# Final RMSNorm of a transformer trunk: squares of three token blocks summed on GpSimd, last block in two groups of 256 tokens

### Which function is being tuned?

```python
up = causal_dwconv(h @ w_up, ffn_conv_w, ffn_conv_b)          # 1024 -> 2 * 2816
ug, uv = split(up, 2)
x = x + g2 * ((silu(ug) * uv) @ w_down)                       # 2816 -> 1024; x is "x2" below
out = x * rsqrt(mean(x * x, axis=-1) + EPS) * final_g         # final RMSNorm, float32
```

### What does the change do?

The squares of blocks 0, 1 and 2 are made and added up by POOL in float32 (two operations per tile, one for m = 0), and PE does one matmul with ones per block. Block 3 becomes two groups of 256 tokens, t = 3 and t = 4, each with eight tiles of 22 matmuls of 256 columns; for these ACT squares and PE sums per tile as before, at 256 columns. All scalings are DVE's. The norms of blocks 0 and 1 stand one tile earlier in DVE's order. SP loads block 3's x2 after block 0's stores instead of after block 1's.

```diff
-DTILE = [(m, t) for m in range(8) for t in range(2)] + [(m, t) for t in (2, 3) for m in range(8)]
-FIN = {18: [(0, m) for m in range(4)], 19: ..., 20: [(1, m) for m in range(4)], 21: ..., 27: [(2, m) for m in range(4)], 28: ...}
+TOK = [(0, 512), (512, 512), (1024, 512), (1536, 256), (1792, 256)]
+DTILE = [(m, t) for m in range(8) for t in range(2)] + [(m, t) for t in (2, 3, 4) for m in range(8)]
+FIN = {17: [(0, m) for m in range(4)], 18: ..., 19: [(1, m) for m in range(4)], 20: ...,
+       28: [(2, m) for m in range(4)], 29: ..., 34: [(3, m) for m in range(4)], 35: ...}
...
 sp_program
-        for t in range(4):
-            if t == 2:
+        for t in range(5):
+            for m in range(8):
+                e.wait_ge("fin_dve", 8 * t + m + 1)
+                h.dma_start(out=outT[m * 128:(m + 1) * 128, tok(t)], in_=x2t(t, m)).then_inc(sem["ov%d" % t], 16)
+            if t == 0:
                 e.wait_ge("ov0", 128)
                 load_x2(3)
...
 pool_program
-        for i in range(2):
-            e.wait_ge("fin_act", i + 1)
-            e.wait_ge("rstd", 8)
-            h.tensor_tensor(x2b[3][:, 2 + 3 * i, :], x2b[3][:, 2 + 3 * i, :], rstd2[1][:], ALU.mult).then_inc(sem["fin_pool"], 1)
+        for d in range(24):
+            m, t = DTILE[d]
+            x2, total = x2t(t, m), fsum[t % 2]
+            e.wait_ge("dn_dve", d + 1)
+            if m == 0:
+                if t == 2:
+                    e.wait_ge("dn_sq", 30)
+                h.tensor_tensor(total[:], x2, x2, ALU.mult).then_inc(sem["dn_sq"], 1)
+                n += 1
+            else:
+                e.wait_ge("dn_sq", n)
+                h.tensor_tensor(fsq[:], x2, x2, ALU.mult).then_inc(sem["dn_sq"], 1)
+                e.wait_ge("dn_sq", n + 1)
...
+                h.tensor_tensor(total[:] if m < 7 else fsb[t % 2][:], total[:], fsq[:], ALU.add).then_inc(sem["dn_sq"], 1)
+                n += 2
...
 pe_program
+        def stats3(t):
+            e.wait_ge("dn_sq", (29, 30, 45)[t])
+            h.matmul(bank(4 + t), ones_bf[:], fsb[t % 2][:], start=True, stop=True).then_inc(sem["st3_mm"], 1)
...
-                mm = h.matmul(bank(d % 4), wd[m][:, kc, :], gbuf[kc][:, cols(t)], start=kc == 0, stop=kc == NFC - 1)
+                mm = h.matmul(bank(d % 4, TOK[t][1]), wd[m][:, kc, :], gbuf[kc][:, tok(t)], start=kc == 0, stop=kc == NFC - 1)
...
-        for d in range(4, 32):
+        for d in range(4, ND):
             down_part(d, 0, NFC)
-            for q in range(0 if d == 4 else d - 2, d - 1):
-                stats(8 + q)
-        stats(38)
-        stats(39)
+            if d in (16, 17):
+                stats3(d - 16)
+            elif d == 26:
+                stats3(2)
+            if d >= 26:
+                stats(d - 18)
+        stats(22)
+        stats(23)
...
 act_program
-        for d in range(32):
+        for t in range(2):
+            e.wait_ge("st3_mm", t + 1)
+            make_rstd(4 + t, 4 + t)
+        for d in range(24, ND):
             m, t = DTILE[d]
             e.wait_ge("dn_dve", d + 1)
-            square(8 + d, x2b[t][:, m, :])
...
+            square(d - 16, x2t(t, m))
+            if d == 27:
+                e.wait_ge("st3_mm", 3)
                 make_rstd(6, 6)
-        for m in (2, 5):
-            h.activation(x2b[3][:, m, :], x2b[3][:, m, :], AF.Copy, scale=p_nfg[:, m:m + 1]).then_inc(sem["fin_act"], 1)
-        e.wait_ge("st_mm", 8 + 32)
-        make_rstd(7, 7)
+            elif d == 33:
+                e.wait_ge("st_mm", 16)
+                make_rstd(7, 4)
+        e.wait_ge("st_mm", 24)
+        make_rstd(8, 5)
...
 dve_program
-        for d in range(32):
+        for d in range(ND):
...
-        e.wait_ge("dn_dve", 32)
-        for m in (0, 1, 3, 4, 6, 7):
-            final_norm(3, m)
+        e.wait_ge("dn_dve", ND)
+        for m in range(8):
+            final_norm(4, m)
```

More of the change, by code:

```diff
@@ L98 @@
 KEND = NP + 8
-DTILE = [(m, t) for m in range(8) for t in range(2)] + [(m, t) for t in (2, 3) for m in range(8)]
-FIN = {18: [(0, m) for m in range(4)], 19: [(0, m) for m in range(4, 8)], 20: [(1, m) for m in range(4)],
-       21: [(1, m) for m in range(4, 8)], 27: [(2, m) for m in range(4)], 28: [(2, m) for m in range(4, 8)]}
+TOK = [(0, 512), (512, 512), (1024, 512), (1536, 256), (1792, 256)]
+DTILE = [(m, t) for m in range(8) for t in range(2)] + [(m, t) for t in (2, 3, 4) for m in range(8)]
+ND = len(DTILE)
+FIN = {17: [(0, m) for m in range(4)], 18: [(0, m) for m in range(4, 8)], 19: [(1, m) for m in range(4)],
+       20: [(1, m) for m in range(4, 8)], 28: [(2, m) for m in range(4)], 29: [(2, m) for m in range(4, 8)],
+       34: [(3, m) for m in range(4)], 35: [(3, m) for m in range(4, 8)]}
 def up_count(n, half):
@@ L117 @@
         + ["u%d" % i for i in range(NU)] + ["wd%d" % m for m in range(8)]
-        + [p + "%d" % t for p in ("xr", "xs", "xd", "ov") for t in range(4)]
+        + [p + "%d" % t for p in ("xr", "xs", "xd", "ov") for t in range(4)] + ["ov4"]
         + ["sq_act", "st_mm", "st2_mm", "rstd_ln", "rstd", "nt_stt", "h2_dve", "h2_act"]
-        + ["up_mm", "up_act", "up_dve", "silu", "gb_mul", "dn_mm", "dn_dve", "fin_act", "fin_pool", "fin_dve"])
+        + ["up_mm", "up_act", "up_dve", "silu", "gb_mul", "dn_mm", "dn_dve", "dn_sq", "st3_mm", "fin_dve"])
 class Lane:
@@ L288, in build_program @@
     x2b = [alloc("x2b%d" % t, [128, 8, 512], F32, at=a) for t, a in enumerate((HY, VT, CA, HY))]
+    fsum = [alloc("fsum%d" % i, [128, 512], F32, at=CA + 16384 + 2048 * i) for i in range(2)]
+    fsq = alloc("fsq", [128, 512], F32, at=CA + 20480)
+    fsb = [alloc("fsb%d" % i, [128, 512], BF16, at=CA + 22528 + 1024 * i) for i in range(2)]
     psum = nc.alloc_psum_tensor("psum", [128, 4096], F32)
@@ L298, in cols, with tok, x2t @@
         return slice(t * 512, (t + 1) * 512)
+    def tok(t):
+        return slice(TOK[t][0], sum(TOK[t]))
+    def x2t(t, m):
+        return x2b[t][:, m, :] if t < 3 else x2b[3][:, m, (t - 3) * 256:(t - 2) * 256]
     def xbm(t, m):
@@ L501, in pool_program @@
                     load_d(m)
-        for i in range(2):
-            e.wait_ge("fin_act", i + 1)
-            e.wait_ge("rstd", 8)
-            h.tensor_tensor(x2b[3][:, 2 + 3 * i, :], x2b[3][:, 2 + 3 * i, :], rstd2[1][:], ALU.mult).then_inc(sem["fin_pool"], 1)
+        n = 0
+        for d in range(24):
[11 more added lines that the diff above has]
+                e.wait_ge("dn_sq", n + 1)
+                if m == 7 and t == 2:
+                    e.wait_ge("st3_mm", 1)
+                h.tensor_tensor(total[:] if m < 7 else fsb[t % 2][:], total[:], fsq[:], ALU.add).then_inc(sem["dn_sq"], 1)
+                n += 2
     def pe_program(h, sem):
@@ L655, in stats @@
             if q < 8:
-                m, b = q, STB[3]
+                m, out, sq = q, bank(STB[3]), sq2[q % 4][:]
             else:
-                m, t = DTILE[q - 8]
-                b = 4 + t
+                m, t = DTILE[q + 16]
+                out, sq = bank(4 + t - 3, 256), sq2[q % 4][:, 0:256]
             e.wait_ge("sq_act", q + 1)
-            h.matmul(bank(b), ones_bf[:], sq2[q % 4][:], start=m == 0, stop=m == 7).then_inc(sem["st_mm"], 1)
+            if q == 8:
+                e.wait_ge("rstd_ln", 6)
+            h.matmul(out, ones_bf[:], sq, start=m == 0, stop=m == 7).then_inc(sem["st_mm"], 1)
+        def stats3(t):
+            e.wait_ge("dn_sq", (29, 30, 45)[t])
+            h.matmul(bank(4 + t), ones_bf[:], fsb[t % 2][:], start=True, stop=True).then_inc(sem["st3_mm"], 1)
         for k in range(CH0 + 96):
@@ L858, in square @@
                 e.wait_ge("st_mm", q - 3)
-            h.activation(sq2[q % 4][:], src, AF.Square).then_inc(sem["sq_act"], 1)
+            n = 512 if q < 8 else 256
+            h.activation(sq2[q % 4][:, 0:n], src, AF.Square).then_inc(sem["sq_act"], 1)
         def make_rstd(r, b):
+            n = 512 if r < 7 else 256
             if 2 <= r < 6:
@@ L865, in make_rstd @@
                 e.wait_ge("fin_dve", 8 * (r - 5))
-            h.activation(rstd2[r % 2][:], bank(b), AF.Ln, bias=EPS, scale=1.0 / D).then_inc(sem["rstd_ln"], 1)
+            h.activation(rstd2[r % 2][:, 0:n], bank(b, n), AF.Ln, bias=EPS, scale=1.0 / D).then_inc(sem["rstd_ln"], 1)
             e.wait_ge("rstd_ln", r + 1)
-            h.activation(rstd2[r % 2][:], rstd2[r % 2][:], AF.Exp, scale=-0.5).then_inc(sem["rstd"], 1)
+            h.activation(rstd2[r % 2][:, 0:n], rstd2[r % 2][:, 0:n], AF.Exp, scale=-0.5).then_inc(sem["rstd"], 1)
         def denom(g):
@@ L947, in act_program @@
             taps(2 * f + 1, 1)
-        for d in range(32):
+        for t in range(2):
+            e.wait_ge("st3_mm", t + 1)
+            make_rstd(4 + t, 4 + t)
+        for d in range(24, ND):
             m, t = DTILE[d]
             e.wait_ge("dn_dve", d + 1)
-            square(8 + d, x2b[t][:, m, :])
[L953 to L959, removed]
-                make_rstd(6, 6)
-        for m in (2, 5):
```

(25 more changed lines are left out.)

### What does the profiler show before the change?

One profiled execution on the slowest core, in us unless ns is written; L12 is line 12 of the kernel. 1 busy time (PEld: TensorE's weight loads), 2 busy tenths in 40 slices (PEclk: granted clock), 3 DMA queues, 4 the chain that ended last, 5 costly groups with the idle time before them and its releaser, 6 DMA issues.

```text
span 864.7 us, 11909 instructions; the slowest of 8 cores (860.5 to 864.7 us)
## 1 busy us (share of the span) xinstructions
PE 781.3 (90%) x4099; PEld 352.1 (41%) x4099; DVE 521.4 (60%) x617; ACT 426.2 (49%) x518; POOL 254.3 (29%) x193
## 2 busy tenths in 40 slices
PE   0338999997999999889999999999999999999993
PEld 0123445443444444334444444444444444444441
DVE  1537698666544487858777777777777721115233
ACT  1236459888677777457544545454554511112111
POOL 2002004332214454423445353544535250000001
PEclk9999999999999999989999999999999999999997
DMA  9998909976551103399533333444333099004632
GB/s 184 188 246 165 160 7 144 127 119 146 50 190 55 49 2 108 138 171 260 50 38 36 37 37 38 41 41 41 37 38 37 1 109 189 1 1 132 161 97 97
DMA packets 112185, 81.42 MB, mean 94 GB/s; under 512 B 71680, under 2 KB 91520, under 8 KB 112000
## 3 DMA queue, kind: packets, MB, share of 16 engines
q0 software_dynamic: 88608, 37.52, 37.6%
q1 hardware_dynamic: 23520, 43.15, 16.0%
HBM read 101.40 MB, written 16.78 MB: 137 GB/s over the span
## 4 chain that ended last, share of the span: by engine, by line
PE 72%; DMA 7%; ACT 7%; issue 5%; DVE 5%; POOL 2%; another core or an unknown queue 1%; DVEq 0%; ACTq 0%; POOLq 0%
PE psum L707 33%; PE psum L727 15%; PE psum L549 10%; DMA wring<-ada_w 7%; ACT pbuf L885 3%; PE psum L639 3%; PE psum L552 2%; PE psum L625 2%; PE psum L604 2%; PE psum L607 1%; DVE xn L990 1%; PE psum L661 1%; ACT h L901 1%; POOL wd L457 1%
## 5 line engine op out<-in xcount | busy, mean ns | idle before, releaser
L707 PE MATMUL psum<-h,uring 128*128 128x512 bf16 x1408 | 304.9, 379 | 2.5 <-ACT h L901 1.6
L707 PEld LDWEIGHTS psum<-h,uring 128*128 128x128 bf16 x1408 | 137.4, 98 | 169.7 <-issue 4.7
L727 PE MATMUL psum<-gbuf,wd 128*128 128x512 bf16 x704 | 156.8, 379 | 1.1 <-POOL gbuf L467 0.7
L549 PE MATMUL psum<-hy,wring 128*128 128x512 bf16 x512 | 116.9, 387 | 9.2 <-DMA wring<-w_in 8.0
L467 POOL TENSOR_TENSOR gbuf<-cg,cv 128x1024 bf16<-128x1024 f32 x44 | 103.9, 2363 | 21.0 <-DVE cv L1162 20.4
L727 PEld LDWEIGHTS psum<-gbuf,wd 128*128 128x128 bf16 x704 | 68.7, 98 | 84.6 <-issue 2.0
L934 ACT ACTIVATE cg<-psum,prm 128x1024 f32<-128x1024 f32 x44 | 52.9, 1203 | 92.0 <-PE psum L707 92.0
L885 ACT ACTIVATE pbuf<-psum 128x1024 bf16<-128x1024 f32 (+3 forms) x112 | 77.2, 702 | 38.6 <-PE psum L607 27.4
L1175 DVE SCALAR_TENSOR_TENSOR x2b<-psum,prm,x2b 128x512 f32<-128x512 f32 x32 | 23.7, 750 | 116.7 <-PE psum L727 116.7
L859 ACT ACTIVATE sq<-x2b 128x512 bf16<-128x512 f32 x32 | 20.1, 630 | 134.7 <-DVE x2b L1175 134.6
L454 POOL DMA_DIRECT2D uring<-w_up x44 | 39.7, 904 | 152.5 <-PE psum L707 152.5
(11 more groups left out here) (107 smaller groups left out, 834.2 us busy)
## 6 DMA issues: line engine op xcount, KB each, us to landing
wring<-ada_w POOLq DMA_DIRECT2D x12, 1024.0 KB, 12.8
uring<-w_up POOLq DMA_DIRECT2D x44, 256.0 KB, 4.5
xn<-xT SPq DMA_DIRECT2D x8, 1024.0 KB, 16.3
xb<-xT SPq DMA_DIRECT2D x8, 1024.0 KB, 11.0
x2d<-xb SPq DMA_DIRECT2D x8, 1024.0 KB, 9.8
x2b<-x2d SPq DMA_DIRECT2D x8, 1024.0 KB, 12.2
outT<-x2b SPq DMA_DIRECT2D x32, 256.0 KB, 3.3
wd<-w_down POOLq DMA_DIRECT2D x8, 704.0 KB, 22.4
```

The source lines that it names most:

```text
L549: mm = h.matmul(bank(ip_bank(i)), w[:, kc, mc * 128:(mc + 1) * 128], hy[:, kc, cols(t)], start=kc == 0, stop=kc == 7)
L707: mm = h.matmul(bank(b), uring[n % NU][:, kc, :], h2[:, kc, cols(t)], start=kc == 0, stop=kc == 7)
L727: mm = h.matmul(bank(d % 4), wd[m][:, kc, :], gbuf[kc][:, cols(t)], start=kc == 0, stop=kc == NFC - 1)
```

### How fast was the old version?

| what | us |
|---|---|
| median of 3 runs (864.96 to 867.51) | 866.53 |
| the profiled execution: its time / the span of its slowest core | 866.77 / 864.7 |
| spans of the eight cores | 860.5 to 864.7 |
| PE busy in the span | 781.3 (90%) |
| chain that ended last: PE on the down projection (L727) | 33% of the span is L707 (up projection), 15% L727 |
| 22 matmuls of one down-projection tile, from start to start | about 4.75 |
| mean of one DVE STT, 1024 / 512 float32 elements | 1.283 / 0.750 |
| mean of one ACT Silu of 1024 / Square of 512 elements | 1.045 / 0.630 |
| mean of one POOL product of 512 float32 elements (L482) | 1.239 |
| output store of 256 KB, issue to landing, median | 3.3 |

### What was predicted before the run?

The prediction took PE to bound the down projection; 4.4 us from PE's queue, 1.3 before the first scaling and 2.7 after it make 8.4, less 0.4 for small waits: 8.0 us saved, to 858.5 us, range 856.0 to 861.5.

### Faster or slower?

Change in run time: -0.74%.

| | before | changed |
|---|---|---|
| median of five runs, us | 866.53 | 859.52 (857.52 to 862.42) |
| ratio, 95% interval | 1 | 0.9926 (0.9908 to 0.9945) |
| profiled execution: time / span of slowest core, us | 866.77 / 864.7 | 857.96 / 856.4 |
| spans of the eight cores, us | 860.5 to 864.7 | 848.4 to 856.4 |

The ratio is 6.4 us (4.8 to 8.0); the medians differ by 7.0 us. The forecast was 858.5 us, 8.0 us less. Ratios use undisturbed runs alone, and a median over runs of which one was disturbed lies up to 0.5 us above that of the others.

The account below looks back on a forecast made before the run.

Parts of the forecast that it names:

- 30 sums of squares leave PE, 17 cheaper ones come: 4.4 us: PE's queue in the down projection: sums taking 6.6 us give way to ones taking 2.2 us, 4.4 us saved.
- 256 columns take half the time of 512: PE's matmuls on the halved last block: each 256-column matmul is followed by the next after 0.11 us.
- The feared way to the other side: Last block's 352 matmuls of 256 columns take 0.135 us each, costing 9.5 us more; kernel 868 us; slower: 0.03.
- 0.4 us for small waits where DVE scales block 2: Deduction for DVE scaling block 2 (3.4 us) beside tiles of 2.4 us: about 0.4 us lost.
- First scaling 1.3 us sooner: Tail, last eviction to first scaling: 4.06 us becomes about 2.8 with 256 elements and no ACT copies ahead, 1.3 saved.
- Of 10.7 us from the first scaling to the end about 2.7 go: Tail's end: DVE's scalings shrink from 6.17 to 3.4 us, SP's issues and landing set the end; about 2.7 us saved.

### Why was the prediction right, and what it had wrong?

The kernel became 7.0 us faster by the medians (866.53 to 859.52), 6.4 us by the ratio; 8.0 us were forecast. The direction and the mechanism were right: PE has less in its queue, and the tail behind its last matmul is shorter. The main cause of the gain is those two together: from the first eviction of a down-projection tile to the end the slowest core needs 145.4 us in place of 155.2. 3.8 us of these 9.8 are PE's (from the first to the last eviction, here called the stretch, 136.6 us in place of 140.4), 6.0 are the tail's (from the last eviction to the end, 8.8 in place of 14.8). Not all of it arrives, since the slowest core comes later to the first eviction. The forecast met the time in part by luck, because two errors had opposite signs: 9.8 us in place of 8.0 saved behind the first eviction, and about 3 us given back ahead of it.

- **"30 sums of squares leave PE, 17 cheaper ones come: 4.4 us."** Right for its larger part. The kernel before with only POOL's sums put in ran its stretch in 135.9 us against 140.4 and was 4.9 us faster (0.9944, 0.9928 to 0.9961). POOL's two operations of 1.0 to 1.5 us per tile kept pace, and PE never waited for them.
- **"256 columns take half the time of 512."** Nearly: 0.109 us against 0.216. In the kernel with only the last block split the stretch grew by 0.8 us (141.2 against 140.4). About 0.4 us of that are the 352 matmuls, each 1.1 ns over half; the other 0.4 are the added sums, which the forecast had counted. So PE's part is 3.8 and not 4.4 us: 0.4 us is the matmuls, and 0.2 are rounding (0.22 for 0.216 us) and a count, since one more sum of either kernel stands behind the last tile (29 and 16 ahead of it, not 30 and 17). The feared way to the other side, 0.135 us each, did not come.
- **"0.4 us for small waits where DVE scales block 2."** The cause was not there: the chain shows no stop of PE in the stretch. DVE did fall behind where POOL sums: four scalings of block 0 took 4.53 us beside POOL, while four such scalings took 2.73 us in the kernel before, where POOL had nothing to do, and the four PSUM banks covered that.
- **"First scaling 1.3 us sooner."** Measured 1.45 (4.06 to 2.61 us).
- **"Of 10.7 us from the first scaling to the end about 2.7 go."** This is the term that was mis-sized: it was 4.5 us (10.7 to 6.2). The forecast's own terms don't give 2.7. Eight issues of SP 0.5 us apart behind a first scaling of 0.42 us, and a landing of 2.5 to 3 us, add up to 6.4 to 6.9 us, 3.8 to 4.3 less than 10.7; 2.7 is about what DVE's scalings alone save (6.17 less 3.4). Measured were 0.55 us to the first issue, 0.49 us from issue to issue and 2.2 us from the last issue to the end. Of the 4.5 us, 2.5 come from taking POOL's products and ACT's copies away: with all eight scalings on DVE and nothing else changed, the kernel before took 8.3 us from the first scaling to the end, its tail was 11.9 us against 14.8, and it was 2.9 us faster (0.9966, 0.9954 to 0.9979). A scaling beside POOL's product took up to 1.85 us, alone 0.74, and the first store, on which all others wait in order, began 1.1 us late. Halving the last group brings the other 2.1 us of the 4.5, and 3.1 of the whole tail (11.9 to 8.8): half the data is left for the tail, and a store of 128 KB landed in 2.0 us against 3.2 for 256 KB.
- **What the sum left out: the give-back ahead of the first eviction.** It took for granted that the slowest core gets there when it did before. In the traced execution it came 1.5 us later, 0.6 us by a later start of the up projection and 0.9 us by a longer stop of PE at the start of the down projection. There POOL issues the six last slices of w_down in front of the last gate products. It stood 5.4 us ahead of the sixth issue in the profile before and 6.2 us after, and PE stopped for 0.74 and 1.62 us. In the kernel with only the last block split, and in the changed kernel with block 3's load in its old place, a stop of 2.8 us on one core was followed by matmuls at 0.43 us each at a granted clock of about 0.5, the 1.2 GHz level, and the stretch of that core was 1.6 to 1.7 us longer. With the sixth load issued behind the gate products no core of the traced executions lost more than 0.1 us there. The changed kernel then took 856.15 us, 3.4 us less, and the kernel before 865.69, 0.5 us less by the medians compared there (0.3 by the ratio), so the change's worth became 9.5 us by the medians and 10.1 by the ratios, in place of 7.0 and 6.4. That the order of issues gave back some 3 us of the gain is thus shown by changing it; each of the two ratios is known to 1.6 us either way, so the size is rough.

The Trainium skill, page "SBUF — State Buffer", section "Who interferes with whom", says that a DVE instruction with two SBUF inputs contends with a GpSimd instruction that reads SBUF, and that the order of issue decides which of two contending instructions blocks. The traces here agree that the two slow each other: a scaling (two SBUF inputs) went from 0.74 to 1.85 us beside POOL, while evictions, which read PSUM and one SBUF tile, kept 0.75 us beside POOL's sums.

In the trace, a stop of PE of 2.83 us was followed, four matmuls later, by a granted clock of 0.51; after stops of 1.62 and 1.95 us on other cores it stayed at 1.00. The Trainium skill, page "TensorE: Matmul & The Clock Gate", section "What's actually happening", says that the clock follows how busy PE has recently been. The trace agrees with that.

Open: why the stop of PE is longer in kernels with the split (from the first down-projection matmul to the first eviction 20.4 to 21.7 us at most, 18.6 without a stop) than in those without (19.4 to 19.5), though their instructions up to there are the same; each was seen in one profiled execution only. Open too is why the slowest core starts the up projection at another time in each traced execution (382.1 to 384.3 us), with nothing changed ahead of it. On two late cores the loads moved some 90 to 145 GB/s, on early cores of the same kernels 183 for most of that time, which fits a shared path to memory, but that wasn't tried. Nor is it shown why the same move was worth so little in the kernel before.

### What carries over to other kernels?

Read a saving against the slowest core and look at the stage ahead as well: an issue of a DMA on POOL can stand for microseconds, and what stands behind it in POOL's order is then late. Issue what is needed last, last. Dividing a tail's elementwise work between DVE and POOL can be slower than DVE alone, above all if the first tile, whose store opens the pipeline, is one of the slowed. Splitting the last block in two, with matmuls of 256 columns, cost 0.8 us of PE here and took 3.1 us off the tail; narrower groups were not tried.

### What did the runs show of the hardware that was not expected?

- Six loads of 704 KB issued by POOL in a row: five took 6.8 us to issue, and POOL stood 1.2 to 7.5 us more before the sixth, 1.2 to 1.9 us on the cores that came early and 3.8 us or more on most of those that came late.
- After PE had waited 2.83 us, with four matmuls behind the wait, its granted clock was 0.51 for 3.4 us; after waits of 1.62 and 1.95 us on other cores it stayed at 1.00.
- Stores of 1 KB per partition moved as the data came, 2.0 us from issue to landing; eight stores of 2 KB per partition moved at 359 to 391 GB/s.
- POOL's product of an SBUF tile with itself took 1.04 us for 512 elements at best (median of 21), the addition of two different tiles behind it 1.26 us; in the old tail its product of two different tiles took no less than 1.26 us.
